# Gated DeltaNet pass: SiLU of v behind the preparations, preparation split, last rows of a group deferred

## The diff under test

Four orders change together. The SiLU of v runs at the start of the group that uses it, behind both preparations, instead of at the end of the group before; TensorE transposes k and v of tile 0 after it, with one unit of `fill` ahead and one behind. A preparation is in two parts: TensorE's norms and sums (`prepare`) and its decay rows and Gram matrices (`grams_of`), ScalarE's norms (`prepare`) and its exponentials (`decay_mats`), with the row transposes of the next input between the parts. VectorE writes the output rows of tile 1 one group later, between its two preparations, and ScalarE takes the root for them there (`output_rstd`), with a sum of squares and a root per tile. At the end of a group VectorE runs the last convolution unit first, then the output sum, then the new state; the scaled v of tile 0 goes into the base inverse, at its step 6.

```diff
--- before.py
+++ after.py
@@ -157,8 +157,8 @@
     vd = vb
     o = [sb(f"o_rows{j}", [P, H, P]) for j in range(2)]
     osq = vh
-    oss = sb("o_sumsq", [P, H])
-    ors = sb("o_rstd", [P, H])
+    oss = [sb(f"o_sumsq{j}", [P, H]) for j in range(2)]
+    ors = [sb(f"o_rstd{j}", [P, H]) for j in range(2)]
     Y = [sb(f"y_rows{i}", [P, H, P]) for i in range(2)]
     yT = sb("y_columns", [P, H, G_TOK])
 
@@ -484,6 +484,10 @@
                 eng.matmul(bS[:, c:c + 1], sq[:, c, :], ones[:, 0:1], start=True, stop=True)
             eng.matmul(bS[:, 8:12], tri, gt[it.p][:, j, :], start=True, stop=True)
             eng.matmul(bS[:, 12:16], ones, gt[it.p][:, j, :], start=True, stop=True).then_inc(scal_full.sem, 1)
+
+        def grams_of(it, j):
+            T = it.g * 2 + j
+            qT, kT, vT = heads(it, j)
             if j == 0:
                 o_sum.after(eng, T - 1)
             else:
@@ -628,15 +632,18 @@
 
             if it.chain:
                 prepare(it, 0)
+                grams_of(it, 0)
                 transposes(it, (0, 1))
-                silu_done.after(eng, it.g)
-                key_value_transposes(it, 0)
+                prepare(it, 1)
                 transposes(it, (2, 3))
-                prepare(it, 1)
+                grams_of(it, 1)
                 if it.y_before:
                     y_transpose(it, it.g - 1, 0)
                     y_transpose(it, it.g - 1, 1)
-                fill(2)
+                fill(1)
+                silu_done.after(eng, it.g)
+                key_value_transposes(it, 0)
+                fill(1)
                 state_products(it, 0)
                 fill(17 if it.fill else 16)
                 inverses(it, fill)
@@ -754,6 +761,9 @@
             eng.activation(rn[:, :], bS[:, 0:8], ACT.Ln, bias=eps[:, 0:1]).then_inc(r_ln.sem, 1)
             r_ln.after(eng, T)
             eng.activation(rn[:, :], rn[:, :], ACT.Exp, scale=-0.5).then_inc(r_exp.sem, 1)
+
+        def decay_mats(it, j):
+            T = it.g * 2 + j
             vec_in.after(eng, T)
             eng.activation(evecs[j][:, :], vec[:, :], ACT.Exp).then_inc(dec_e.sem, 1)
             if j == 0:
@@ -807,10 +817,12 @@
             T = it.g * 2 + j
             o_sum.after(eng, T)
             eng.activation(osq[:, :, :], o[j][:, :, :], ACT.Square).then_inc(o_sq.sem, 1)
+
+        def output_rstd(T, j):
             o_red.after(eng, T)
-            eng.activation(ors[:, :], oss[:, :], ACT.Ln, bias=eps[:, 0:1], scale=1.0 / P).then_inc(o_ln.sem, 1)
+            eng.activation(ors[j][:, :], oss[j][:, :], ACT.Ln, bias=eps[:, 0:1], scale=1.0 / P).then_inc(o_ln.sem, 1)
             o_ln.after(eng, T)
-            eng.activation(ors[:, :], ors[:, :], ACT.Exp, scale=-0.5).then_inc(o_rs.sem, 1)
+            eng.activation(ors[j][:, :], ors[j][:, :], ACT.Exp, scale=-0.5).then_inc(o_rs.sem, 1)
 
         def silu_keys(it):
 
@@ -824,23 +836,27 @@
 
         def silu_values(it):
 
-            p = 1 - it.p
             eng.preload_act_table_set(SILU)
-            conv.after(eng, it.g + 1)
-            eng.activation(QKV[p][:, 8:, :], QKV[p][:, 8:, :], ACT.Silu).then_inc(silu_done.sem, 1)
+            conv.after(eng, it.g)
+            eng.activation(QKV[it.p][:, 8:, :], QKV[it.p][:, 8:, :], ACT.Silu).then_inc(silu_done.sem, 1)
             eng.preload_act_table_set(EXP_LN)
 
         def body(it):
             if it.chain:
                 prepare(it, 0)
+                if it.y_before:
+                    output_rstd(it.g * 2 - 1, 1)
+                decay_mats(it, 0)
                 take_h(it, (0, 1))
-                take_keys(it, 0)
+                prepare(it, 1)
                 take_h(it, (2, 3))
-                prepare(it, 1)
+                decay_mats(it, 1)
                 if it.y_before:
                     take_y(it, it.g - 1, 0)
                     take_y(it, it.g - 1, 1)
+                silu_values(it)
                 take(it, "ba")
+                take_keys(it, 0)
                 z_sigmoid(it)
                 if it.fill:
                     gate_exps(it.g + 1)
@@ -864,11 +880,10 @@
                 take_keys(it, 1)
                 take(it, "z0")
                 output_norm(it, 0)
+                output_rstd(it.g * 2, 0)
                 take_new(it, 1)
                 take(it, "z1")
-                if it.fill:
-                    silu_values(it)
-                else:
+                if not it.fill:
                     take_glu(it, 3)
                 output_norm(it, 1)
                 return
@@ -891,6 +905,7 @@
         eng.wait_ge(params_in, 16 * 7)
         eng.activation(nega[:, :], nega[:, :], ACT.Exp).then_inc(once, 1)
         over_groups(eng, body)
+        output_rstd(NT - 1, 1)
         take_y(last, NG - 1, 0)
         take_y(last, NG - 1, 1)
 
@@ -996,6 +1011,8 @@
             base_in.after(eng, g)
             for k in range(1, BASE - 1):
                 rest = BASE - 1 - k
+                if k == 6:
+                    scaled_values(it, 0)
                 upd = sol_tmp[:, 0:rest * k].rearrange("p (i c) -> p i c", i=rest)
                 low = sol[:, k + 1:, 0:k]
                 if k > 1:
@@ -1066,16 +1083,12 @@
 
         def output_sumsq(it, j):
             o_sq.after(eng, it.g * 2 + j)
-            eng.tensor_reduce(oss[:, :], osq[:, :, :], AX.X, ALU.add).then_inc(o_red.sem, 1)
-
-        def output_rows(it, j):
-            T = it.g * 2 + j
-            o_rs.after(eng, T)
-
-            if it.y_before:
-                it.full(eng, f"y{j}")
-            z_silu.after(eng, it.g)
-            by_head(Y[j], o[j], ors, ZS[it.p][:, j, :].rearrange("p (h n) -> p h n", h=H), ALU.mult).then_inc(y_rows.sem, 1)
+            eng.tensor_reduce(oss[j][:, :], osq[:, :, :], AX.X, ALU.add).then_inc(o_red.sem, 1)
+
+        def output_rows(g, p, j):
+            o_rs.after(eng, g * 2 + j)
+            z_silu.after(eng, g)
+            by_head(Y[j], o[j], ors[j], ZS[p][:, j, :].rearrange("p (h n) -> p h n", h=H), ALU.mult).then_inc(y_rows.sem, 1)
 
         def silu_z(it):
             z_exp.after(eng, it.g)
@@ -1119,10 +1132,12 @@
         def body(it):
             if it.chain:
                 prepare(it, 0)
+                if it.y_before:
+                    eng.wait_ge(bank_full, it.base + 1)
+                    output_rows(it.g - 1, 1 - it.p, 1)
                 prepare(it, 1)
                 if it.fill:
                     gates_in(it)
-                scaled_values(it, 0)
                 base_inverse(it)
                 silu_z(it)
                 if it.fill:
@@ -1156,12 +1171,13 @@
                 decayed(it, 1)
                 meanwhile(it, (5, 0))
                 normed(it.g + 2, (1,))
+                meanwhile(it, (5, 1))
+                output_sum(it, 1)
                 new_state(it, 1)
-                output_sum(it, 1)
-                output_rows(it, 0)
-                meanwhile(it, (5, 1))
                 output_sumsq(it, 1)
-                output_rows(it, 1)
+                if it.y_before:
+                    it.full(eng, "y0")
+                output_rows(it.g, it.p, 0)
                 if not it.fill:
                     conv_ops(2 * CONF_TAPS)
                     glu_part(it, 2)
@@ -1185,6 +1201,8 @@
         eng.wait_ge(once, ONCE + 1)
         normed(0)
         over_groups(eng, body)
+        eng.wait_ge(bank_full, last.base + 1)
+        output_rows(NG - 1, (NG - 1) % 2, 1)
 
 
     def pool(eng):
```

## The program it belongs to

```python
h = rmsnorm(x, norm_mix); u = h @ w_in
qkv = silu(causal_dwconv(qkv, conv_w))            # 4 taps
q, k, v = split(qkv, 3)
beta = sigmoid(b_logit); g = -exp(a_log) * softplus(a_logit + dt_bias)
q = l2norm(q) * dk ** -0.5; k = l2norm(k); gc = cumsum(g)
decay = exp(where(incl, gc[..., :, None] - gc[..., None, :], -inf))
a_mat = where(strict, beta * (k @ k.T) * decay, 0)
u_c, w_c = triangular_solve(a_mat + I, [beta * v, beta * exp(gc) * k])
qk = (q @ k.T) * decay
# chunk by chunk
v_new = u_i - w_i @ S
o_i = q_i @ S + qk_i @ v_new
S = S * g_last + k_i.T @ v_new
o = o * rsqrt(mean(o * o) + EPS) * o_norm * silu(z)
# then: Conformer convolution, output projection, top-2 mixture of 32 experts, final norm
```

## Baseline

| | before |
|---|---|
| time, median of 3 runs | 2404.83 us (2403.6 to 2408.7) |
| the profiled execution | 2409.1 us, span 2407.1 us |
| PE busy | 2223.7 us (92%) |
| DVE busy | 1415.4 us (59%) |
| ACT busy | 776.2 us (32%) |
| POOL busy | 356.6 us (15%) |
| chain that ended last | PE 67%, issue 17%, DVE 10%, DMA 2%, ACT 1%, POOL 1% |

### Profiler output for the unedited kernel

One profiled execution on the slowest core, in us unless ns is written; L12 is line 12 of the kernel. 1 busy time (PEld: TensorE's weight loads), 2 busy tenths in 40 slices (PEclk: granted clock), 3 DMA queues, 4 the chain that ended last, 5 costly groups with the idle time before them and its releaser, 6 DMA issues.

```text
span 2407.1 us, 41831 instructions
## 1 busy us (share of the span) xinstructions
PE 2223.7 (92%) x13792; PEld 1544.5 (64%) x13793; DVE 1415.4 (59%) x3863; ACT 776.2 (32%) x1885; POOL 356.6 (15%) x359
## 2 busy tenths in 40 slices
PE   7999999999998589999998849999999999999997
PEld 6878878788787476666774435555555555555553
DVE  2576677677776979989989353333333333333333
ACT  2443443443534242222321212222222232222222
POOL 0000000000000000000000002333333333323332
PEclk9999898898998789999998969999999999999998
DMA  5001001000013222211211174847568944899543
GB/s 192 20 10 38 30 10 38 19 20 29 16 33 99 79 82 79 78 39 41 79 62 62 68 296 168 355 186 271 225 260 324 366 175 167 332 407 375 206 172 111
DMA packets 120280, 338.14 MB, mean 140 GB/s; under 512 B 41640, under 2 KB 56104, under 8 KB 103792
## 3 DMA queue, kind: packets, MB, share of 16 engines
q1 hardware_dynamic: 94896, 278.05, 30.5%
q0 software_dynamic: 25280, 58.79, 7.1%
HBM read 293.75 MB, written 66.06 MB: 149 GB/s over the span
## 4 chain that ended last, share of the span: by engine, by line
PE 67%; issue 17%; DVE 10%; DMA 2%; ACT 1%; POOL 1%; SPq 0%; DVEq 0%; POOLq 0%; ACTq 0%
PE bank L2035 23%; PE bank L2047 11%; PE bank L429 7%; PE bank L1400 7%; PE bank L1365 6%; DVE conv_out L1556 4%; PE bank L2022 2%; PE bank L2043 2%; DMA expert_w<-in_w_up 1%; PE bank L442 1%; PE bank L1430 1%; PE bank L417 1%; PE bank L1358 1%; DVE conv_out L1106 1%; PE bank L1386 1%
## 5 line engine op out<-in xcount | busy, mean ns | idle before, releaser
L2035 PE MATMUL bank<-expert_w,gathered_T 128*64 128x256 f32 x4992 | 576.6, 384 | 11.9 <-issue 5.4
L2035 PEld LDWEIGHTS bank<-expert_w,gathered_T 128*64 128x64 f32 x4992 | 355.3, 138 | 232.0 <-issue 63.7
L429 PE MATMUL bank<-hT,mixer_weights 128*128 128x256 f32 x1536 | 341.5, 381 | 0.0
L429 PEld LDWEIGHTS bank<-hT,mixer_weights 128*128 128x128 f32 x1536 | 288.8, 190 | 39.0
L2047 PE MATMUL bank<-expert_w,hidden_T 128*64 128x512 f32 x1248 | 298.2, 598 | 0.0
L2160 DVE COPY gate_rows<-bank 128x128 f32<-128x128 f32 x156 | 45.5, 292 | 315.7 <-ACT sigmoid_gate L2097 315.7
L1365 PE MATMUL bank<-hT,mixer_weights 128*128 128x256 f32 x896 | 196.4, 380 | 0.7 <-ACT hT L1453 0.7
L1556 DVE SCALAR_TENSOR_TENSOR conv_out<-glu,dw_taps,conv_out 128x256 f32<-128x256 f32 x480 | 192.5, 474 | 0.0
L1365 PEld LDWEIGHTS bank<-hT,mixer_weights 128*128 128x128 f32 x896 | 171.1, 191 | 24.6 <-ACT hT L1453 1.1
L1556 DVE SCALAR_TENSOR_TENSOR conv_out<-qkv,dw_taps,conv_out 128x256 f32<-128x256 f32 x420 | 168.7, 473 | 0.0
L2097 ACT ACTIVATE sigmoid_gate<-bank 128x128 f32<-128x128 f32 x156 | 43.3, 278 | 384.7 <-PE bank L2035 384.7
(11 more groups left out here) (304 smaller groups left out, 3193.7 us busy)
## 6 DMA issues: line engine op xcount, KB each, us to landing
expert_w<-in_w_gate SPq DMA_DIRECT2D x64, 1024.0 KB, 6.8
expert_w<-in_w_up SPq DMA_DIRECT2D x64, 1024.0 KB, 11.8
expert_w<-in_w_down SPq DMA_DIRECT2D x64, 1024.0 KB, 14.7
x_group<-in_x SPq DMA_DIRECT2D x16, 1024.0 KB, 5.1
residual<-in_x SPq DMA_DIRECT2D x8, 1024.0 KB, 9.4
x_rows<-x_mixed SPq DMA_DIRECT2D x8, 1024.0 KB, 5.1
h_rows<-h_ffn SPq DMA_DIRECT2D x8, 1024.0 KB, 7.4
mixer_weights<-in_w_in SPq DMA_DIRECT2D x3, 2048.0 KB, 18.4
```

The costliest lines, as they stand in the source:

```text
L429: ins = eng.matmul(dst[:, (q // 2) * G_TOK:(q // 2 + 1) * G_TOK], w_sb[:, k, c * P:(c + 1) * P], hT[:, k, :], start=(k == 0), stop=(k == K ...
L2035: ins = eng.matmul(bGU[part][q * TOK:(q + 1) * TOK, 0:2 * COLS], xT[:, c, j * TOK:(j + 1) * TOK], wgu[half][:, :, k, at:at + COLS], start= ...
```

## A guess before measuring

TensorE, otherwise full, was taken to be starved at group boundaries. Seven boundaries giving about 54 us, plus 1 to 2 us into group 0, less about 3 us at the end, made about 52 us: 2353 us, range 2336 to 2376 us.

## Measured

Faster: a run takes 1.2% less time than it did.

The changed kernel takes 2376.03 us (median; 2373.7 to 2377.88) against 2405.78 us (2403.6 to 2408.7) for the kernel before: ratio 0.9881, 95% interval 0.9868 to 0.9893, or 29.75 us less. The forecast was 2353 us, in a range of 2336 to 2376 us; the measured time lies at the upper bound, 0.03 us outside.

The account below looks back on a forecast made before the run.

Parts of the forecast that it names:

- The main cause of the gain: Group boundary: ScalarE's 4.87 us convolution wait before the SiLU of v, with two table loads, holds back tile 0's preparation, starving TensorE.
- The boundary: First norm product of a group to first projection product: about 18 us instead of 25.8 us, 7.5 to 8 us less.
- the full stretch that follows moves as a whole: Behind each boundary: the inverse after the preparations starts earlier by the boundary's gain, so TensorE's full stretch shifts equally.
- group 0: Boundary into the first group, 15.5 us before, without output rows ahead and hardly an idle gap: small gain, 1 to 2 us.
- The transposes of k and v: Behind the SiLU of v on TensorE: they only change places with projection work; no size of their own given.
- seven equal boundaries: Boundaries from group to group in the DeltaNet pass: seven, each shortened alike, together giving about 54 us.
- The end of the pass: End of group 7: last output rows now stand behind five convolution taps (2.56 us), giving back about 3 us.
- The sum: Whole kernel: seven boundaries, group 0 and the end of the pass together make it about 52 us faster.

## Review

### Why the direction was right and the time was not

**The main cause of the gain.** The forecast said that ScalarE's wait for the convolution ahead of the SiLU of v, with two table loads, held back the preparation of tile 0 and starved TensorE. That holds. The changed kernel is 29.75 us faster (2405.78 to 2376.03 us). With both the SiLU at the end of the group and the convolution order as before, and all else as changed, it took 2399.59 us: these two parts are worth 23.6 us. The forecast gave this credit to the SiLU's move alone. With the convolution order as before, moving the SiLU does bring 22.3 us (2399.59 to 2377.32 us), but in the kernel with the new convolution order it brings only 5.0 us (2381.03 to 2376.03 us). The wait ahead of the SiLU was 4.87 us in the kernel before and in the one with both put back; once VectorE runs that convolution unit first, the wait is 1.03 us and the SiLU can stand where it stood. Either part is nearly enough, and their gains don't add. The two table loads around the SiLU took 1.28 us each; the Trainium skill, on the page "ScalarE activation tables: per-element evaluation and per-set limits", section "What a function is on this engine", gives 1283 ns for one, and the trace agrees. The other parts, the divided preparation, the transposes between and the deferred rows, together with the new place of the scaled values, bring the remaining 6.2 us. The new place of the scaled values by itself costs 22.1 us in the changed kernel. If it costs as much in the other, the rest of the parts save about 28 us; that is an estimate, for they were not run by themselves, and how they share it stays open.

**The boundary: right, the gain a little too small.** The forecast put a boundary between groups, from the first norm product to the first projection product, at 18 us instead of 25.8 us. The one into group 2 took 16.3 us, 9.5 us less where 7.5 to 8 us were expected. The granted clock over this boundary rose from 0.74 to 0.90 as TensorE's idle time in it fell (1.00 is 2.4 GHz, half of it 1.2 GHz).

**The step that failed first: "the full stretch that follows moves as a whole".** The forecast looked at the preparations and passed over one call: the scaling of v for tile 0 moved from ahead of the base inverse into its sixth step. The base inverse is VectorE's, and it could not start before its blocks had been transferred (283.84 us in group 2), so that the scaling in the sixth step came at 286.44 us. TensorE, ready earlier, waited 2.23 us for it in that group and 15.9 us in the pass, where it had waited 0.6 us, and lost clock besides. With that one call back ahead of the base inverse the kernel took 2353.95 us, 22.1 us less. This is the largest part of the miss, and it also explains group 0, for which the forecast had a gain of 1 to 2 us: it reached the state products of its tile 0 at 158.65 us, 4.1 us later than before, and with the call back 3.0 us earlier than before. The transposes of k and v, said only to change places with projection work, also gave part of the boundary's gain back: their 0.88 us moved from the counted stretch into the next. From the first projection product to the end of the first products with the state (in group 2) it is 12.6 us where it was 9.2 us, so that 9.5 us of gain became 6.1 us for the group.

**The second step that failed: seven equal boundaries.** Measured from group to group, six of the seven periods got 6.0 to 8.5 us shorter; the one between groups 2 and 3 got 1.5 us longer, 96.6 us between neighbours of 89.3 and 89.8 us. There TensorE's loop over the groups jumps back. TensorE stands idle for 4.74 us and then works at a low clock: the first norm products took 3.54 us instead of 1.84 us, and norm products to projection took 19.6 us at a granted clock of 0.65. With the loop written out the same stretch took 16.4 us at 1.00, the period was 88.8 us like the others, and the kernel took 2367.77 us, 8.3 us less. The kernel before had the same idle time, 4.78 us, but writing its loop out brought nothing (2408.08 us, ratio 1.0009, 0.9999 to 1.0018). The six other boundaries from group to group in that kernel had a wait of over 5 us ahead of the row transposes and a low clock behind it; at the jump this wait was 0.63 us, and 5.15 us once the loop was written out. So there the idle time at the jump took the place of a loss that was there anyway, and the change removed that loss everywhere but at the jump. In the forecast's own measure the boundary at the jump was 20.5 us before and not 25.8 us, with the 4.78 us ahead of it, and became 19.6 us. The row of 4.78 us stood in the trace of before; asking what it becomes when the waits behind it are removed would have found it. The Trainium skill, on the page "Runtime: NRT & Kernel Launch", section "Instruction fetch mechanics", says that a taken branch whose target lies outside the fetched window forces a fetch of the target before execution goes on. By that rule an idle time at the jump that is gone when the loop is written out is expected, and the two pairs of kernels agree; that it is a fetch is not seen in the profile, which shows only idle time that nothing ended.

**The end of the pass: right.** The last output rows behind the remaining convolution taps were to give back about 3 us. From the last group's state products of tile 0 to the start of the last output rows it is 20.5 us instead of 18.1 us, and to the next pass 27.8 us instead of 25.3 us.

**The sum.** 52 us were forecast, 29.75 us measured. The place of the scaled values costs 22.1 us and the loop's jump 8.3 us, each measured with its cause taken away; the larger gain of the boundaries made up for part of these 30 us. Both at once were not taken away, so that the two add up is not shown. The trace of the kernel with the scaled values put back speaks for it: its period at the jump is still 94.5 us, between neighbours of 86.8 us.

### What to carry to other kernels

When a change lets an engine arrive earlier, list every wait of that engine in the stretch behind, the hidden ones too, and ask for each what it will do once the engine is early: here a wait of 0.6 us became 15.9 us, and an idle 4.8 us at a loop's jump, free until then, became 8.3 us of the time. An operation that another engine needs should go ahead of a wait for a transfer, not into the work that the transfer releases. Where two parts of a change cure the same wait, put each back alone and both together; the credit can't be read from one run.

### What was unexpected in the hardware

A lower clock within a boundary did not make that boundary longer. The boundary into group 4 of the changed kernel ran at full clock throughout (window; us, then busy time of PE, PEld, DVE, ACT and POOL, granted clock, DMA share, GB/s), and then the first projection products:

```profile
445.40:461.70 16.30, 13.14 (x99) 11.84 (x97) 14.58 (x52) 8.26 (x20) 3.09 (x3) 1.00 0.21 69
...
461.67 7.36 PE L417 MATMUL bank<-mixer_weights,hT 128*128 128x200 f32 x32 [2.70 <-ACT y_columns L741]
```

It took 16.3 us with TensorE busy for 13.14 us, and the boundary into group 2 took 16.3 us with TensorE busy for 14.65 us at 0.90: in both, the end of the stretch was a wait for ScalarE's `y_columns`, the transposed output rows, 2.70 and 1.21 us. The clock was not free for all that. Behind the longer wait the 32 projection products took 7.36 us, behind the shorter one 5.68 us. In these two boundaries a gain in clock was no gain in time, because TensorE was not what the others waited for.

TensorE's idle time at the jump back of the loop was 4.74 and 4.78 us in two kernels, and VectorE had one of 2.27 us there in the kernel before. All of them were gone with the loop written out. A low clock followed on TensorE, and in the changed kernel the jump cost 8.3 us of time, in the kernel before none.
